# Sample rows projected token-major in four column tiles, pool steps joined, and all engine orders laid out anew

## What was changed

The sample rows' projection is turned round. Their normalised rows `hTs`, padded with zeros from 16 to 32 columns, become the stationary operand, and the weights stream 512 columns at a time into four column tiles of 32 (`zt`: q, u, gate_attn, gate_pool in the tiles 0 to 3, 32 matmuls); v and k follow in two column tiles with 128 columns each (`zk`, 16 matmuls). VectorE copies the 128x512 result to SBUF, ScalarE the 64x128 one, and TensorE transposes them back (`tt`: four f32 transposes of 128x128, `tk`: one). The token-major copies are also what is stored, so the four transposes of `snu` and their copy are gone. The pool steps of the four groups are joined to one on VectorE (`spl`) and one on TensorE (`pps`). All of ORDER is new: the sequence of all five engines and the banks, over the whole kernel; the copies of the cached keys and values from DRAM to DRAM (`old.0` to `old.7`) on the SP queue, which stood together after `td.1.3`, now are spread from `xd.13` to behind `fin_u`. The diff is cut; of ORDER only lines with the sample steps and with these copies are shown.

```diff
 
-SMPJ = [K] + list(range(Q0, Q0 + 4)) + list(range(U0, U0 + 4)) + list(range(GA0, GA0 + 8))
-SMPV = 18 * NSMP
+SMPJ = (Q0, U0, GA0, GP0)
 ENGINES = ("PE", "ACT", "DVE", "POOL", "SP")
 
...
-        z1.3.9@1 z.3.9 z1.3.3@2 z.3.3 z1.3.6@0 nrm.3.9@3 z.3.6 z1.3.14@2 z.3.14 nrm.3.6@3 z1.s.0@1 z.s.0
-        z1.3.2@3 z.3.2 nrm.s.0@0 z1.3.7@2 z.3.7 ga1.2.1@3 ga.2.1 nrm.3.7@0 ga1.2.2@1 ga.2.2 ga1.2.3@0 ga.2.3
-        snu@2 pp.s.0@3 pp.s.1@1 pp.s.2@0 snk@2 ssc.0@3 pp.s.3@1 z1.3.8@0 ssc.1@2 z.3.8 out1.1.1.0@1 z1.2.9@3
-        nrm.3.8@2 z.2.9 out.1.1.0 z1.3.5@2 nrm.2.9@0 z.3.5 out1.1.1.1@1 out.1.1.1 spv@02 sc.2.0 fin_u@3
...
+        z.3.9 z1.3.6@0 nrm.3.9@2 z.3.6 z1.3.14@3 z.3.14 nrm.3.6@2 zt.s@1 ga1.2.1@2 zk.s@0 z1.3.2@1 z.3.2 pv.1.7
+        z1.3.7@3 tt.s@0 tk.s@1 ga.2.1 z.3.7 nrm.s.0@2 ga1.2.2@2 nrm.3.7@1 snk@0 ga.2.2 ga1.2.3@0 ssc.0@1 ga.2.3
+        z1.3.8@3 pps@0 ssc.1@2 z.3.8 z1.2.9@1 nrm.3.8@2 out1.1.1.0@0 out.1.1.0 z.2.9 z1.3.5@2 nrm.2.9@0 z.3.5
...
-        out.0.2.1 out.0.3.1 xd.14 xd.15 td.1.0 oldp xd.16 old.0 xd.17 old.1 out.1.0.1 td.1.1 old.2 fin_kv td.1.2
-        old.3 td.1.3 old.4 old.5 old.6 old.7 snu snk out.1.1.1 fin_u out.s.0.1 out.1.2.1 td.2.0 td.2.1 out.1.3.1
...
+        ld.17 old.1 ld.16 out.0.3.1 xd.15 old.4 xd.14 old.5 old.3 td.1.0 xd.16 xd.17 td.1.1 old.0 td.1.2 snu
+        out.1.0.1 td.1.3 out.1.1.1 out.s.0.1 fin_kv td.2.0 old.2 td.2.1 out.1.2.1 out.1.3.1 td.2.2 fin_u snk
+        old.6 out.2.0.1 td.2.3 out.2.2.1 oldp out.2.1.1 out.3.0.1 out.3.1.1 out.2.3.1 out.3.2.1 out.3.3.0
...
-        hTs = sb("hT2", [128, 8, NSMP], BF16)
+        hTs = sb("hT2", [128, 8, 32], BF16)
...
-        vsf = sb("vsf", [16, 128])
+        zst, zkv = nwb[:, 0:TT], nwb[0:64, TT:TT + 128]
...
-                    if src == SMP:
-                        for i in range(9 * half, 9 * half + 9):
-                            for k in range(8):
-                                if i < 17:
-                                    h.matmul(bank[:, i * N:(i + 1) * N], win[:, SMPJ[i], k, :], H[:, k, :],
-                                             start=(k == 0), stop=(k == 7))
-                                else:
-                                    ins = h.matmul(bank[0:N, SMPV:SMPV + 128], H[:, k, :], win[:, V, k, :],
-                                                   start=(k == 0), stop=(k == 7))
...
+                elif kind == "zt":
+
+                    rows_there(pe, XSMP)
+                    pe.wait_ge(s_ones, 3)
+                    for gi in range(9):
+                        pe.wait_ge(s_win[gi], 16)
+                    bank_free(pe, step)
+                    for k in range(8):
+                        for i in range(4):
+                            ins = h.matmul(bank_of(step)[32 * i:32 * i + 32, :].rearrange("p (c d) -> p c d", c=4),
+                                           hTs[:, k, :], win[:, SMPJ[i]:SMPJ[i] + 4, k, :], start=(k == 0),
+                                           stop=(k == 7), tile_position=(0, 32 * i))
+                    ins.then_inc(s_fill, 1)
+                elif kind == "zk":
+                    rows_there(pe, XSMP)
+                    pe.wait_ge(s_ones, 3)
+                    pe.wait_ge(s_win[0], 16)
+                    bank_free(pe, step)
+                    for k in range(8):
+                        for i in range(2):
+                            ins = h.matmul(bank_of(step)[32 * i:32 * i + 32, 0:128], hTs[:, k, :],
+                                           win[:, (V, K)[i], k, :], start=(k == 0), stop=(k == 7),
+                                           tile_position=(0, 32 * i))
+                    ins.then_inc(s_fill, 1)
+                elif kind == "tt":
+                    pe.wait_ge(s_dve, C.by_dve[("zt", SMP)])
+                    pe.wait_ge(s_cst2, 16)
+                    bank_free(pe, ("z", SMP, K))
+                    for c in range(4):
+                        ins = h.transpose(bank_of(("z", SMP, K))[:, c * 128:(c + 1) * 128],
+                                          zst[:, c * 128:(c + 1) * 128], identf)
+                    ins.then_inc(s_fill, 1)
+                elif kind == "tk":
+                    pe.wait_ge(s_act, C.by_act[("zk", SMP)])
+                    pe.wait_ge(s_cst2, 16)
+                    bank_free(pe, step)
+                    h.transpose(bank_of(step)[:, 0:64], zkv, identf[0:64, 0:64]).then_inc(s_fill, 1)
+                elif kind == "pps":
+                    pe.wait_ge(s_wpool, 16)
+                    pe.wait_ge(s_dTs, 1)
+                    bank_free(pe, step)
+                    for g in range(4):
+                        ins = h.matmul(bank_of(step)[:, g * N:(g + 1) * N], wpool[:, g, :], dTs[:, g, 0:N],
+                                       start=True, stop=True)
+                    ins.then_inc(s_fill, 1)
...
-                elif kind == "snu":
-                    pe.wait_ge(s_smp, 1)
-                    bank_free(pe, step)
-                    for g in range(4):
-                        ins = h.transpose(bank_of(step)[0:N, g * 128:(g + 1) * 128], uTs[:, g, 0:N], identf)
-                    ins.then_inc(s_fill, 1)
...
-                        h.activation(out=sq[i % 2][:, 0:T], in_=bank[:, 0:T], func=AF.Square).then_inc(s_sq, 1)
                         if src == SMP:
-                            h.activation(out=vsf[:], in_=bank[0:N, SMPV:SMPV + 128], func=AF.Copy)
-                            h.activation(out=vsb[:], in_=bank[0:N, SMPV:SMPV + 128], func=AF.Copy)
-                            h.activation(out=smp[:], in_=bank[:, 5 * N:17 * N].rearrange("p (j b) -> p j b", b=N),
+                            act.wait_ge(s_fill, C.filled[("tk", SMP)])
+                            h.activation(out=sq[i % 2][:, 0:N], in_=bank_of(("tk", SMP))[:, 32:32 + N], func=AF.Square)
+                            h.activation(out=sq[i % 2][:, N:5 * N].rearrange("p (c b) -> p c b", b=N),
+                                         in_=by_group(bank)[:, :, 0, 0:N], func=AF.Square).then_inc(s_sq, 1)
+                            h.activation(out=smp[:].rearrange("p (i c) b -> p i c b", i=3),
+                                         in_=by_group(bank)[:, :, 1:4, 0:N].rearrange("p c i b -> p i c b"),
                                          func=AF.Copy).then_inc(s_smp, 1)
+                        else:
+                            h.activation(out=sq[i % 2][:, 0:T], in_=bank[:, 0:T], func=AF.Square).then_inc(s_sq, 1)
...
+                elif kind == "zk":
+                    act.wait_ge(s_hn, len(XBLK))
+                    act.wait_ge(s_fill, C.filled[step])
+                    h.activation(out=vsb[:], in_=bank_of(step)[0:N, 0:128], func=AF.Copy)
+                    h.activation(out=zkv, in_=bank_of(step)[0:64, 0:128], func=AF.Copy).then_inc(s_act, 1)
...
+                        kin = bank_of(("tk", SMP))[:, 32:32 + N]
+                        h.scalar_tensor_tensor(out=kTs[:], in0=kin, scalar=cst[:, C_KW:C_KW + 1],
                                                in1=L[:, 0:N], op0=ALU.mult, op1=ALU.mult)
-                        h.scalar_tensor_tensor(out=kTfs[:], in0=bank[:, 0:N], scalar=cst[:, C_KW:C_KW + 1],
+                        h.scalar_tensor_tensor(out=kTfs[:], in0=kin, scalar=cst[:, C_KW:C_KW + 1],
                                                in1=L[:, 0:N], op0=ALU.mult, op1=ALU.mult)
-                        ins = h.scalar_tensor_tensor(out=qTs[:].rearrange("p c b -> p (c b)"), in0=bank[:, N:5 * N],
-                                                     scalar=cst[:, C_QW:C_QW + 1], in1=L[:, N:5 * N],
+                        ins = h.scalar_tensor_tensor(out=qTs[:], in0=by_group(bank)[:, :, 0, 0:N],
+                                                     scalar=cst[:, C_QW:C_QW + 1],
+                                                     in1=L[:, N:5 * N].rearrange("p (c b) -> p c b", b=N),
                                                      op0=ALU.mult, op1=ALU.mult)
...
+                elif kind == "pps":
+                    dve.wait_ge(s_fill, C.filled[step])
+                    dve.wait_ge(s_smp, 2)
+                    for g in range(4):
+                        ins = h.scalar_tensor_tensor(out=mixTs[:, 4 + g, 0:N], in0=bank_of(step)[:, g * N:(g + 1) * N],
+                                                     scalar=cst[:, C_PS + g:C_PS + g + 1], in1=sgps[:, g, 0:N],
+                                                     op0=ALU.mult, op1=ALU.mult)
+                    ins.then_inc(s_dve, 1)
+                elif kind == "zt":
+                    dve.wait_ge(s_hn, len(XBLK))
+                    dve.wait_ge(s_fill, C.filled[step])
+                    h.tensor_copy(out=zst, in_=bank_of(step)[:]).then_inc(s_dve, 1)
...
                 elif kind == "spl":
-                    g = step[1]
-                    w_ = POOLW[g]
                     dve.wait_ge(s_dve, C.by_dve[("hist", 1)])
                     dve.wait_ge(s_smp, 1)
```

(64 more changed lines are left out.)

111 lines of the change are left out of this document (42 added, 69 removed).

## What the kernel has to compute

```python
def _project(x, norm_w, w_in, q_norm_w, k_norm_w):
    z = _rms(x, norm_w) @ w_in      # 1024 -> 2304 columns
    q = _rms(z[..., :o1].reshape(B, T, N_KV_HEADS, GROUP, HEAD_DIM), q_norm_w)
    k = _rms(z[..., o1:o2].reshape(B, T, N_KV_HEADS, HEAD_DIM), k_norm_w)
    v, g_a, u, g_p = ...            # the other columns of z
...
# sample rows: one position each, 128 cached keys and values, 15 cached rows of u
kk = jnp.concatenate([cache_k.astype(k.dtype), k], axis=1)
vv = jnp.concatenate([cache_v.astype(v.dtype), v], axis=1)
o = _sink_attn(q, kk, vv, q_pos, k_pos, sinks)
u_ext = jnp.concatenate([state_pool[l].astype(u.dtype), u], axis=1)
...
    # pool: trailing mean over 2, 4, 8, 16 positions, by channel group, minus the token
    outs.append(win / cnt - u_tok[..., lo:hi])
y = jnp.einsum('btgc,gcd->btgd', d, w_pool.astype(jnp.float32))
...
mixed = jnp.concatenate([attn_o * jax.nn.silu(g_a), pool_o * jax.nn.silu(g_p)], axis=-1)
return x + mixed @ w_out
```

## Where the time went without the edit

| what | us |
|---|---|
| time, median of 3 runs (lowest to highest) | 267.86 (265.76 to 268.27) |
| the profiled execution's own time | 266.32 |
| span of its slowest core (core 3) | 264.8 |
| TensorE matmul busy in that span | 247.1 (93%) |
| ScalarE busy | 182.6 (69%) |
| VectorE busy | 149.9 (57%) |
| GpSimd busy | 85.4 (32%) |
| longest wait of TensorE, once, at the start, for a DMA | 3.4 |
| spans of the 8 cores | 261.2 to 264.8 |

### Profiler output for the unedited kernel

The page is one execution under the profiler, slowest core; times in us unless marked ns, Lnnn a source line. Parts: engine busy times, 40 slices in busy tenths (PEclk is TensorE's granted clock), DMA queues, the critical chain, the costliest instruction groups (busy, mean ns, idle before and its releaser), DMA issues.

```text
span 264.8 us, 5392 instructions; the slowest of 8 cores (261.2 to 264.8 us)
## 1 busy us (share of the span) xinstructions
PE 247.1 (93%) x1768; PEld 121.1 (46%) x1768; DVE 149.9 (57%) x252; ACT 182.6 (69%) x277; POOL 85.4 (32%) x92
## 2 busy tenths in 40 slices
PE   4989899999899999999998889999999999899995
PEld 1456454555444443434454344474545444344442
DVE  1674633168768896324318985133526886875563
ACT  4458789889999896676799847866752856236900
POOL 2386000156815684400007651504106013112110
PEclk9999999999999999999999999979999999999999
DMA  6999999999998898700254995460004184941043
GB/s 175 280 210 214 189 230 169 167 229 219 293 241 127 178 262 238 154 4 0 89 62 109 116 221 123 62 120 0 10 0 158 34 241 116 278 147 80 0 162 158
DMA packets 23788, 38.84 MB, mean 147 GB/s; under 512 B 14288, under 2 KB 14960, under 8 KB 23617
## 3 DMA queue, kind: packets, MB, share of 16 engines
q1 hardware_dynamic: 19919, 27.50, 40.5%
q0 software_dynamic: 3696, 10.88, 22.4%
q10 hardware_dynamic: 146, 0.11, 0.4%
HBM read 34.67 MB, written 11.21 MB: 173 GB/s over the span
## 4 chain that ended last, share of the span: by engine, by line
PE 55%; DMA 14%; ACT 10%; DVE 8%; issue 7%; POOL 3%; SPq 1%; ACTq 1%; DVEq 0%; POOLq 0%
PE B L520 26%; PE B L624 10%; PE B L534 5%; DMA mixT<-mixt 5%; DMA xb<-xh 4%; DVE hn L819 4%; DMA spf<-sp 3%; DMA hT<-hn 2%; PE B L544 2%; PE BS L568 2%; PE BO L588 2%; ACT hn L718 2%; DVE dT L863 2%; PE B L511 1%; ACT L790 1%
## 5 line engine op out<-in xcount | busy, mean ns | idle before, releaser
L520 PE MATMUL B<-hT,win 128*128 128x512 bf16 x408 | 98.0, 382 | 0.8 <-DMA win<-w_in 0.3
L624 PE MATMUL B<-wout,mixT 128*128 128x512 bf16 x256 | 61.5, 379 | 1.3 <-DMA mixT<-mixt 1.3
L520 PEld LDWEIGHTS B<-hT,win 128*128 128x128 bf16 x408 | 38.1, 98 | 43.8 <-issue 4.9
L1047 POOL TENSOR_TENSOR mixt<-og,sga 128x512 bf16<-128x512 f32 x16 | 22.0, 1374 | 83.8 <-DVE og L905 54.4
L790 ACT ACTIVATE PT<-BS 128x1024 bf16<-128x1024 f32 x32 | 32.7, 1023 | 22.8 <-PE BS L568 14.7
L1029 POOL TENSOR_TENSOR pta<-uT 128x527 f32<-128x527 f32 x16 | 17.9, 1116 | 69.7 <-ACT uT L759 29.7
L890 DVE TENSOR_TENSOR PT<-PT,cstf 128x1024 bf16<-128x1024 bf16 x32 | 27.0, 850 | 16.9 <-ACT PT L790 16.8
L624 PEld LDWEIGHTS B<-wout,mixT 128*128 128x128 bf16 x256 | 23.3, 97 | 28.8 <-issue 4.4
L534 PE MATMUL B<-win,hT 128*128 128x512 bf16 x128 | 30.4, 379 | 0.0
L848 DVE SCALAR_TENSOR_TENSOR qTn<-B,cstf,lnb 128x512 bf16<-128x512 f32 x16 | 12.0, 751 | 27.3 <-ACT lnb L784 27.2
L819 DVE SCALAR_TENSOR_TENSOR hn<-xb,st,nwb_s 128x1024 bf16<-128x1024 f32 x16 | 22.9, 1435 | 6.9 <-ACT st L724 6.6
(11 more groups left out here) (140 smaller groups left out, 296.7 us busy)
## 6 DMA issues: line engine op xcount, KB each, us to landing
xb<-xh SPq DMA_DIRECT2D x12, 512.0 KB, 6.9
yb<-xh SPq DMA_DIRECT2D x12, 512.0 KB, 6.3
y<-yb SPq DMA_DIRECT2D x12, 512.0 KB, 4.4
win<-w_in POOLq DMA_DIRECT2D x9, 512.0 KB, 19.2
xb<-xh POOLq DMA_DIRECT2D x4, 512.0 KB, 15.7
wout<-w_out POOLq DMA_DIRECT2D x8, 256.0 KB, 37.9
y<-xb SPq DMA_DIRECT2D x3, 512.0 KB, 2.6
nks<-ck SPq DMA_DIRECT2D x3, 256.0 KB, 5.0
```

The costliest lines, as they stand in the source:

```text
L520: ins = h.matmul(bank[:, 0:T], win[:, j, k, :], H[:, k, 0:T], start=(k == 0), stop=(k == 7))
L624: ins = h.matmul(bank[:], mixT[src % 2][:, m, b * 128:(b + 1) * 128], wout[:, m, nh * 512:(nh + 1) * 512], start=(m == 0), stop=(m == 7))
L1047: h.tensor_tensor(out=mixt[:], in0=og[:], in1=sga[:, b, :], op=ALU.mult).then_inc(s_mixa, 1)
```

## On the chip

Run time went up by 5.8%.

The changed kernel takes 283.03 us (median of 4 runs, 280.92 to 284.76) where the kernel before takes 268.06 us (265.76 to 272.76) on the same chip. The ratio is 1.0585, with a 95% interval of 1.0464 to 1.0706. Forecast were 264.9 us, and 268.4 us at most. A chip has a slower state at a lower clock, so a ratio given with an interval is taken over fast runs alone and need not be the quotient of the medians beside it, and in the first four experiments, where cores 0 to 3 ran at a clock of about 0.97 in every run of the kernel before, the median spans of cores 4 to 7 are compared.

What follows compares the result with a forecast made beforehand. TensorE, busy for 93% of the span, was taken as the bound. Gains of 2.0 us (projection), 0.5 us (pool steps) and 0.5 us (clock) summed to about 3.0 us, giving 264.9 us, between 260.8 and 268.4.

Steps and rivals of the forecast that it cites:

- The term for the new order: Rest of the order, whole kernel: a few microseconds to win or as many to lose; counted as nothing, range widened.
- about 3 us won on the sample rows: Sample rows: 2.0 us from projection and transposes, 0.5 us from pool steps, 0.5 us from the clock.
- The price of the turned projection: Sample rows' projection: 1.9 us for 32 matmuls in four column tiles, 0.5 us for k and v.
- The four transposes back: Behind the turned projection: about 0.5 us, which dropping `snu` gives back; one more transpose of about 0.1 us.
- The old form: Sample rows' projection before: 4.5 us, against 2.5 us for the turned form, a gain of 2.0 us.
- the clock dip: Behind the old projection on core 3: clock at 0.58, 8 matmuls cost 1.2 us extra; 0.5 us of it counted.
- time taken from TensorE's queue there comes off the end: Sample rows' projection: TensorE has no gaps there, so time saved in its queue should shorten the whole span.
- the new copies would not be waited for: New VectorE and ScalarE copies: they lie behind other projection blocks, so no wait was expected.
- The joined pool steps: Sample rows' pool steps: joining them removes short gaps, such as 0.32 us before one; 0.5 us counted.
- The way to be slower that was named: First 100 us: moved cache copies meet row loads and transposing DMAs; 5 us lost against 3 won, about 270 us.

Runs made afterwards that it cites:

- the first four experiments: Turned sample steps in old orders, 272.1 us; changed kernel with old SP queue, 288.22 us; old queue, new compute orders only before about 203 us, 280.01 us, or only after, 286.1 us.

## Review

### Why the forecast of a faster kernel was wrong

**The term for the new order was the one that failed.** The forecast added up about 3 us won on the sample rows and counted nothing for the new sequence of all five engines and of the banks, as it might win or lose a few microseconds. The new order lost about 15 us, the whole of the measured loss. With the turned sample steps alone, woven into the old orders, the median span of cores 4 to 7 was 264.3 us against 263.5 before; with single-column activations added to that kernel, which bring ScalarE's table loads ahead of its waits, it took 266.76 us against 266.82 us. With the new orders of the compute engines up to the last projection block of tile 3, about 200 us into the span, and the old orders behind it and in the DMA queue, the span of cores 4 to 7 was 274.8 us against 263.5. The diff showed that the order was all new, so the range should have been as wide as that: TensorE, busy for 93% of the span, depends on every other engine being done a little ahead of it.

**The main mechanism that could be isolated is table loads behind waits.** ScalarE changes its function table, between Silu and Exp or Ln, 41 times before and 37 times after, at 1283 ns a load. In the kernel before it stood idle for 3.4 us in all ahead of those loads (the very first left out): it was nearly always late enough to start a load at once, and the load ran while TensorE worked. In the new order it stands idle for 18.9 us ahead of them. A load behind such a wait begins only when the wait is over, so 1.28 us are added to a round trip that TensorE may then wait for. With one single-column activation of the wanted function ahead of the wait at each change of table, and nothing else changed, the changed kernel's ratio to before fell from 1.0585 to 1.0305 (1.0182 to 1.0427), about 7.5 us of the 15, and the idle time ahead of the loads to 0.6 us. The same activations left the kernel before at 1.0002 (0.9950 to 1.0053). The Trainium skill (ScalarE: Activation LUTs, "Table-load gate") says that the load is placed right before the activation that needs it; the trace of the changed kernel agrees, with the load at 70.99 us directly ahead of its activation at 72.29 us and behind an idle time of 1.40 us.

**The other half is in the new orders too, and is only partly named.** Two kernels with the turned steps, the table loads ahead of the waits and the old order of the DMA queue were run on one chip. With the compute engines in the old orders throughout it took 266.76 us, and with their new orders in the first 200 us 274.36 us, which is 7.6 us more, and 1.0258 of the kernel before (1.0195 to 1.0320). Without the activations that bring the table loads ahead, the new orders in these 200 us had cost 11.3 us in the span of cores 4 to 7, so the loads take about 4 us of that. As the changed kernel has 1.0305 with the same activations, most of what is left lies in the first 200 us, though a wait of 1.7 us where new and old orders meet may be the hybrid's own. On the six cores with all 1673 matmuls recorded, TensorE's median idle time is 21.0 us against 18.3, and its busy time for the same matmuls 248.4 us against 245.3; why they take longer is open. The largest new wait there is 2.6 us for the gated attention of tile 0's last block on GpSimd, which took 2.24 us instead of the usual 1.27 beside a VectorE instruction that took 2.04 us; others are 1.5 us behind the sample rows' norm, 0.63 us with the old orders, and 1.2 to 2.2 us for the weights at the start, at most 1.2 us with the old orders. Against these, the waits for the scores' Exp are shorter, at most 0.5 us where the old orders have 2.0 to 2.6 us. In the tail of the changed kernel the transposing DMAs of mixT are waited for, 0.8 to 5.4 us by core. No run takes these away one by one, so their shares stay open.

**The price of the turned projection was about right, but what it replaced was taken too dear, and the gain did not reach the end.** Forecast were 1.9 us for the 32 matmuls in column tiles and 0.5 us for v and k; they took 1.91 and 0.62 us. The 32 matmuls of 512 columns would by estimate take 7.1 us one after another (8 take 1.89 us and one alone 0.38, so each further one (1.89 - 0.38) / 7 = 0.216 us), so the four tiles ran 3.7 times as fast. The Trainium skill (TensorE: Matmul & The Clock Gate, "Why this matters for your kernels") has 2.38 times for three such tiles; the trace agrees that such tiles run side by side, with 3.7 times for four. The four transposes back took 0.60 us, as those that were dropped, and the fifth 0.27 us instead of 0.1. The old form was priced at 4.5 us on a core whose clock was already falling: its 8 matmuls for v took 1.02 us there and 0.61 us on the other seven, so that part of the clock dip was counted twice. Where the clock stayed up it took 4.19 us, and the gain was 1.4 us and not 2.0. Two more steps failed: that time taken from TensorE's queue there comes off the end, and that the new copies would not be waited for. In the old orders, with table loads out of the way, a stretch of 25.79 us around the sample rows became 25.54 us. TensorE now waits 0.72 us for a bank and 0.63 us on the longer chain of copy, transpose, square, norm, Ln and Exp. The joined pool steps, counted as 0.5 us, took away two waits of 0.52 us together, but 0.34 us of wait for the same gate came back at the next step.

**The clock dip behind the old projection did go, and others came.** In the kernel before, the clock fell behind the sample rows' projection on three of eight cores: 8 matmuls took 3.59, 3.45 and 3.10 us on the cores 0, 1 and 3 and 1.90 us on the others that recorded all 8. Behind the turned projection they took 1.90 us on every core that recorded all 8, and the 0.5 us counted for this was a fair guess for that place. But in the last third the clock is now lower: from 200 to 240 us the granted clock was 0.91 on core 6 and 0.96 on the cores 0 and 3, where it was 1.00 on all three before. On core 6, after a wait of 2.48 us for mixT, 4 matmuls took 1.73 us where 4 take 1.03 us at full clock, and the granted clock of 224 to 232 us was 0.79, between the two levels of 1.2 and 2.4 GHz. Whether the waits brought the clock down was not tested:

```profile
223.08 1.03 PE L662 MATMUL B<-wout,mixT 128*128 128x512 bf16 x4
226.59 1.73 PE L662 MATMUL B<-wout,mixT 128*128 128x512 bf16 x4 [2.48 <-DMA mixT<-mixt]
```

**The way to be slower that was named was not the way it went.** It had the moved copies of the cached keys and values collide with row loads and transposing DMAs in the first 100 us, for about 270 us. TensorE's waits for the weights did grow there, to 1.3 to 3.2 us by core from at most 0.8 us, but they are 1.4 to 2.9 us with the copies back where they were, so the orders of the compute engines make them. And giving the changed kernel the old order of the DMA queue made it slower still: the median span of cores 4 to 7 was 284.9 us against 263.5 before, 21.4 us more where the changed kernel loses 15. One wait there was 6.81 us for a transpose on core 2. A likely reason, not tested by itself, is that the queue's order has to fit that of the compute engines. Taking the last three of these copies out of the output phase gave 1.0541 instead of 1.0585, a difference inside the intervals. The old queue itself already had five of the nine copies among the loads and transposes of tile 1 (`oldp`, `old.0` to `old.3`), and only `old.4` to `old.7` stood together behind `td.1.3`.

### What to carry to other kernels

When a change lays the order of engines out anew in a kernel whose busiest engine has few gaps, count that as the largest term of the forecast, with a range of its own on both sides, however exactly the arithmetic part can be priced. In a kernel whose engines pass work round in a ring, look at the idle time ahead of ScalarE's table loads: where it is not near zero, the loads stand behind waits, and a single-column activation of the wanted function ahead of the wait takes them off the path. A cheaper form of a step that adds a round trip through other engines gives back what it saves unless there is other work of that length to put in between.

### What was not expected of the hardware

An order with fewer table loads (37 against 41) cost more time by them. In the trace a load starts only when the wait of its activation is over: 1.28 us of load behind 1.40 us of wait, though the load needs nothing of what is waited for, as it moves ahead of the wait when a single-column activation asks for the table there. The single-column activation that moves it costs 0.20 us on ScalarE, and in the kernel before, with 40 of them, the total time did not move (1.0002).
